# Prompt projections ahead of the expert phase, the rest of each prompt tile interleaved with expert batches on a six-slot ring

### What is the reference?

```python
x = x + gate1 * W_out(concat[SSD(h), FoX(h), ChunkMLP(h)])   # h  = RMSNorm(x)*(1+scale1)+shift1
x = x + gate2 * PEER(h2)                                     # h2 = RMSNorm(x)*(1+scale2)+shift2

def peer(h, wq, keys, u_tab, v_tab):          # 8 heads, 128 x 128 keys, 16 experts a head
    q = (h @ wq).reshape(-1, 8, 2, 128)
    s = einsum('nhid,hikd->nhik', q, keys)
    top_s, top_i = top_k(s, 16)
    cand = top_s[:, :, 0, :, None] + top_s[:, :, 1, None, :]          # 16 x 16 sums
    cidx = top_i[:, :, 0, :, None] * 128 + top_i[:, :, 1, None, :]
    best_s, best_pos = top_k(cand, 16)
    eidx = take_along(cidx, best_pos); g = softmax(best_s)
    act = gelu(einsum('nhkd,nd->nhk', u_tab[eidx], h))
    return einsum('nhk,nhkd->nd', g * act, v_tab[eidx])
```

### Which lines change?

Phase A keeps only tile 0. A new phase (A1) runs the input projections of the eight prompt tiles and stores them to DRAM (proj_x, proj_r), with the folding of the keys and the routing of tile 0 between them; the folded keys go to DRAM as well (wk_d). The ring takes over the buffer of the projection weights. A mixed phase then walks the rest of the prompt tiles in 16 segments each; after most segments every engine does its part of one expert batch (108 batches in all). The routing of prompt tiles 1 and 2 (MID) lies in this phase too, in narrow steps that read the folded keys again from DRAM. The rest of the batches (436) follow in the manner of before. The ring has six slots instead of eight, so three batches are under way; `gathered` runs on GpSimd, `peer` and `tile` below it on TensorE, `batch` and `mid` on VectorE. The cut diff:

```diff
-RING = 8
+RING = 6
...
+        proj_x = nc.dram_tensor("proj_x", [NT, P, NB * P], F32).ap()
+        proj_r = nc.dram_tensor("proj_r", [NT, P, NROW], F32).ap()
+        h2d = nc.dram_tensor("h2d", [3, P, DM], F32).ap()
+        wk_d = nc.dram_tensor("wk_d", [2 * PH, P, KD, PK], F32).ap()
+        eidx_d = nc.dram_tensor("eidx_d", [P, NSLOT // 2], U32).ap()
...
+        ring = sb("ring", [P, RING, 2 * DM])
+        h2p = sb("h2p", [P, 4, DM])
+        yout = sb("yout", [P, DM])
...
+        A1_SLOTS, R0_STEPS, R0_QUARTER, R0_CHOSEN = 5, 19, (15, 20), 25
...
+                for n in range(1, NT + 1):
+                    hTn = hTs[n % 2]
+                    pe.wait_ge(sem("a_hT_dve"), n)
+                    pe.wait_ge(sem("a_hT_act"), n)
+                    prev(pe, sem("a_xbc_out"), n - 1)
+                    for b in range(NB):
+                        for k in range(KD):
+                            mm = pe.matmul(bank[2 + b // 4][:, (b % 4) * P:(b % 4 + 1) * P], win[:, k, b * P:(b + 1) * P], hTn[:, k, :], start=(k == 0), stop=(k == KD - 1))
+                    mm.then_inc(sem("a_xbc"), 1)
+                    route(slot_of(n, 0))
+                    for q, (bk, col, w, name, free, times) in enumerate(((4, C_VFD, N_VFD, "a_vfd", "a_qk_out", n - 1), (0, C_UM, 512, "a_um", "a_z_out", n - 1),
+                                                                        (4, C_QK, 512, "a_qk", "a_vfd_out", n), (0, C_Z, 512, "a_z", "a_um_out", n))):
+                        prev(pe, sem(free), times)
+                        for k in range(KD):
+                            mm = pe.matmul(bank[bk][:, 0:w], hTn[:, k, :], win[:, k, col:col + w], start=(k == 0), stop=(k == KD - 1))
+                        mm.then_inc(sem(name), 1)
+                        if n < NT and q in (1, 2):
+                            x_turned(n + 1, q - 1)
+                        route(slot_of(n, q + 1))
...
+                    act.activation(stage[:, 512:1024], bank[0][:, :], ACT.Gelu_apprx_tanh).then_inc(sem("a_um_out"), 1)
+                    act.activation(stage[:, 0:512], bank[0][:, :], ACT.Silu).then_inc(sem("a_z_out"), 1)
...
+        NSEG = 16
+        CP_SEGS = lambda n: (1, 3, 5, 7, 9, 11, 13, 15) if n == 1 else (0, 1, 2, 3, 4, 5, 7, 8, 9, 11, 12, 13, 14, 15)
+        B_OF = lambda n: 8 + 14 * (n - 2) if n > 1 else 0
+        B_MIXED = B_OF(NT + 1) + 2
+        NBATCH = NSLOT // 4 + NT * (NSLOT // 2)
+        where = lambda b: (0, b) if b < NSLOT // 4 else (1 + (b - NSLOT // 4) // (NSLOT // 2), (b - NSLOT // 4) % (NSLOT // 2))
+        AHEAD = RING // BATCH
...
+        MID = (1, 2)
+        M_START = {1: 14, 2: 40}
+        M_STEPS = 20
+        M_CHOSEN = 12
...
+        LATE = MID[-1] + 1
+        SUM_BANK = lambda n: 0 if n >= LATE and n % 2 else 6
...
+                def tile_in(n):
+                    rows = slice((n - 1) * P, n * P)
+                    if n > 1:
+                        sp.wait_ge(sem("conv_hist"), n)
+                    sp.dma_start(xbc[:, :, 3:P + 3], proj_x[n - 1].rearrange("p (b n) -> p b n", b=NB)).then_inc(sem("t_xbc_in"), 16)
+                    if n > 1:
+                        sp.wait_ge(sem("k_norm"), n)
+                        sp.wait_ge(sem("v_copied"), n)
+                    sp.dma_start(qkv, proj_r[n - 1][:, 1024:NROW]).then_inc(sem("t_qkv_in"), 16)
+                    if n > 1:
+                        sp.wait_ge(sem("y_gated"), n)
+                        sp.wait_ge(sem("mlp_out"), n)
+                    sp.dma_start(zs[:, :], proj_r[n - 1][:, 0:512]).then_inc(sem("t_row_in"), 16)
+                    sp.dma_start(um[:, :], proj_r[n - 1][:, 512:1024]).then_inc(sem("t_row_in"), 16)
...
+                def gathered(b):
+                    n, j = where(b)
+                    for k in range(j * BATCH, (j + 1) * BATCH):
+                        at = BEFORE(n) + k
+                        if k == 0:
+                            if n == 0:
+                                pool.wait_ge(sem("route_in"), 32)
+                            elif n < LATE:
+                                pool.wait_ge(sem("m_routed"), n)
+                            else:
+                                pool.wait_ge(sem("routed"), n - LATE + 1)
                             pool.sem_inc(sem("pool_fence"), 1)
+                        pool.wait_ge(sem("slot_free"), at + 1)
                         pool.sem_inc(sem("pool_fence"), 1)
+                        pool.indirect_dma_start(ring[:, at % RING, :], None, a["uv"], bass.IndirectOffsetOnAxis(eidxs[n % 2][:, k:k + 1], 0)).then_inc(sem(f"landed{at % RING}"), 16)
+                def cp(b):
+                    for n in MID:
+                        if b == M_START[n] - 2:
+                            power(ssum[:, :], ss2m[:, :], DM, "m_sq", n, "m_rs")
+                    if b + AHEAD < NBATCH:
+                        gathered(b + AHEAD)
...
+                def peer(b):
+                    n, j = where(b)
+                    if j == 0 and n:
+                        pe.wait_ge(sem("sum_read"), n if n < LATE else n - 1)
+                    ks, last = range(j * BATCH, (j + 1) * BATCH), b == NBATCH - 1
                     pe.wait_ge(sem("dg"), BEFORE(n) + ks[-1] + 1)
                     for c in range(2):
                         for k in ks:
+                            at, sl = ROWS_OF(n, k % GROUPS(n), c), (BEFORE(n) + k) % RING
+                            bk = SUM_BANK(n) + (c if n else 0)
+                            mm = pe.matmul(bank[bk][at, :], dg[:, sl, :], ring[:, sl, DM + 512 * c:DM + 512 * c + 512],
                                            start=(k < GROUPS(n)), stop=(k >= SLOTS(n) - GROUPS(n)), tile_position=(0, at.start))
                             if c and not last:
                                 mm.then_inc(sem("slot_free"), 1)
                         if last:
                             mm.then_inc(sem("last_sum"), 1)
...
+                def cp(b):
+                    for n in MID:
+                        d = b - M_START[n]
+                        if 0 <= d < M_STEPS // 2:
+                            for step in (2 * d, 2 * d + 1):
+                                mid(n, step)
+                    peer(b)
...
+                def tile(n, seg):
+                    if seg < 2 and n > 1:
+                        out_half(n - 1, seg)
+                    elif seg == 2:
+                        pe.wait_ge(sem("lg"), n + 1)
+                        pe.wait_ge(sem("fox_out"), n)
+                        pe.matmul(bank[2][:, 0:12], upto[:, :], lg[:, :], start=True, stop=True)
+                        pe.matmul(bank[2][:, 16:28], ones[:, :], lg[:, :], start=True, stop=True).then_inc(sem("sums"), 1)
+                    elif seg == 3:
+                        pe.wait_ge(sem("seg_rhs"), n + 1)
+                        pe.wait_ge(sem("xmid_ready"), n)
+                        for c in range(2):
+                            mm = pe.matmul(bank[3 + c][:, :], after[:, :], segr[:, 512 * c:512 * c + 512], start=True, stop=True)
+                        mm.then_inc(sem("seg"), 1)
+                        pe.wait_ge(sem("conv"), n + 1)
+                        for b in range(5):
+                            mm = turn(bank[b // 3][:, (b % 3) * P:(b % 3) * P + P], xc[:, b, :])
+                        for g in range(G):
+                            r = slice(64 * g, 64 * g + 64)
+                            mm = pe.matmul(bank[g][:, 3 * P:4 * P], xc[r, 4, :], xc[r, 5, :], start=True, stop=True)
+                        mm.then_inc(sem("xtok_mm"), 1)
...
+                    elif seg == 13:
+                        weigh(n, 0)
+                        by_key(n, 2)
+                        pe.wait_ge(sem("vn"), n + 1)
+                        for g in range(4):
+                            mm = pe.matmul(bank[3][:, g * 64:g * 64 + 64], wsT[:, g, :], vn[:, g * 64:g * 64 + 64], start=True, stop=True)
+                        mm.then_inc(sem("mlp_mm"), 1)
+                    elif seg == 14:
+                        weigh(n, 1)
+                        by_key(n, 3)
+                    elif seg == 15:
+                        weigh(n, 2)
+                        weigh(n, 3)
+                        pe.wait_ge(sem("mix_y"), n + 1)
+                        for k in range(4):
+                            mm = turn(bank[0][:, k * P:(k + 1) * P], mix[:, k * P:(k + 1) * P])
...
+                def batch(b):
+                    n, j = where(b)
+                    dotted(b)
+                    if n and j == (0 if n < LATE else FINISH_AT):
+                        finish(n - 1)
+                def mid(n, d):
+                    if d == -1:
+                        dve.wait_ge(sem("m_rs"), n)
+                        dve.tensor_scalar(yout[:, :], x_even[:, :], ssum[:, 0:1], None, ALU.mult).then_inc(sem("m_xn"), 1)
+                    c, part = divmod(d - 4, 2)
+                    if 0 <= c < 4:
+                        for e in range(5 * part, 5 * part + 5):
```

(178 more changed lines are left out.)

1437 lines of the change are left out of this document (951 added, 486 removed).

### What did one profiled run look like?

How to read it: one execution, slowest core, us unless ns; L and a number is a source line. 1 busy time by engine, 2 the same in 40 slices (tenths; PEclk the granted TensorE clock), 3 DMA queues, 4 the chain that set the end, 5 groups by cost and what they waited for, 6 DMA issues and landing times.

```text
span 3636.0 us, 34059 instructions
## 1 busy us (share of the span) xinstructions
PE 2201.0 (61%) x11159; PEld 817.1 (22%) x11159; DVE 2207.3 (61%) x5414; ACT 1020.3 (28%) x3394; POOL 1376.6 (38%) x1186
## 2 busy tenths in 40 slices
PE   5999999987646644644663465456446544644333
PEld 4556666654111110101110110101011110101000
DVE  1344433436965875786587568657856865785444
ACT  1222322224232233223222322332232233223222
POOL 0000000003444454444445444544444454444553
PEclk7899999997757655665665676567557656665555
DMA  8410001036999999999999999999999999999998
GB/s 324 156 34 21 21 24 36 15 121 252 396 372 422 421 421 421 421 416 416 421 416 417 414 421 415 415 422 419 412 418 421 417 417 413 421 416 414 420 421 355
DMA packets 196658, 1219.43 MB, mean 335 GB/s; under 512 B 35712, under 2 KB 36672, under 8 KB 55936
## 3 DMA queue, kind: packets, MB, share of 16 engines
q0 software_dynamic: 156672, 1140.92, 76.0%
q1 hardware_dynamic: 39808, 76.34, 5.9%
HBM read 1205.68 MB, written 11.50 MB: 335 GB/s over the span
## 4 chain that ended last, share of the span: by engine, by line
DMA 46%; DVE 9%; PE 8%; ACT 5%; issue 5%; POOL 5%; POOLq 0%; SPq 0%; ACTq 0%; DVEq 0%
DMA shared<-in_uv,eidx_even 24%; DMA shared<-in_uv,eidx_odd 22%; PE bank L1026 6%; DVE shared L1377 6%; POOL shared L990 5%; ACT dg L1160 2%; ACT wt L1156 2%; PE bank L1038 1%; ACT ge L1153 1%; DVE eidx_odd L1336 0%; DVE eidx_even L1336 0%; PE bank L1050 0%; DVE ti L1254 0%; DVE shared L1256 0%; DVE bp L1254 0%
## 5 line engine op out<-in xcount | busy, mean ns | idle before, releaser
L1377 DVE CUSTOM_DVE_ANT_0 shared<-shared,h2p 128x1024 f32<-128x1024 f32 x1088 | 1325.4, 1222 | 883.7 <-DMA shared<-in_uv,eidx_even 482.9
L1026 PE MATMUL bank<-shared,dg 128*32 128x512 f32 x4352 | 927.8, 939 | 1345.4 <-ACT dg L1160 1345.4
L990 POOL DMA_INDIRECT shared<-in_uv,eidx_even x576 | 705.9, 1225 | 805.2 <-PE bank L1026 649.1
L990 POOL DMA_INDIRECT shared<-in_uv,eidx_odd x512 | 623.3, 1217 | 679.7 <-PE bank L1026 588.7
L1153 ACT ACTIVATE ge<-dots 128x2 f32<-128x2 f32 x544 | 110.7, 203 | 1907.6 <-DVE dots L1377 1907.4
L1026 PEld LDWEIGHTS bank<-shared,dg 128*32 128x32 f32 x4352 | 104.1, 130 | 2115.8 <-ACT dg L1160 2089.1
L1013 PE MATMUL bank<-wk,h2T 128*128 128x512 f32 x512 | 427.7, 936 | 0.0
L1160 ACT ACTIVATE dg<-four,wt 128x32 f32<-128x32 f32 x1088 | 290.2, 314 | 17.7
L393 PE MATMUL bank<-shared,hT 128*128 128x512 f32 (+3 forms) x576 | 209.2, 542 | 0.0
L1013 PEld LDWEIGHTS bank<-wk,h2T 128*128 128x128 f32 x512 | 110.8, 266 | 321.1 <-issue 321.1
L296 POOL TENSOR_SCALAR qr<-qs 128x8 f32<-128x8 f32 (+1 forms) x9 | 1.8, 197 | 405.6 <-DVE qs L747 405.6
(11 more groups left out here) (281 smaller groups left out, 2159.0 us busy)
## 6 DMA issues: line engine op xcount, KB each, us to landing
wout<-in_w_ada SPq DMA_DIRECT2D x10, 2048.0 KB, 11.4
shared<-in_w_in SPq DMA_DIRECT2D x1, 10288.0 KB, 34.8
shared<-in_uv,eidx_even POOLq DMA_INDIRECT x576, 12.5
shared<-in_uv,eidx_odd POOLq DMA_INDIRECT x512, 12.6
kh<-in_w_ada SPq DMA_DIRECT2D x2, 2048.0 KB, 13.8
wout<-in_w_out SPq DMA_DIRECT2D x1, 4096.0 KB, 13.0
xn<-in_x_prompt SPq DMA_DIRECT2D x8, 512.0 KB, 5.1
xt<-in_x_prompt SPq DMA_DIRECT2D x8, 512.0 KB, 4.3
```

What stands on the lines that cost most here:

```text
L990: pool.indirect_dma_start(ring[:, k % RING, :], None, a["uv"], bass.IndirectOffsetOnAxis(eidxs[n % 2][:, k:k + 1], 0)).then_inc(sem(f"land ...
L1026: mm = pe.matmul(bank[SUM_BANK(n) + c][at, :], dg[:, k % RING, :], ring[:, k % RING, DM + 512 * c:DM + 512 * c + 512], start=(k < GROUPS(n ...
L1377: ins = dve.tensor_tensor_reduce(ring[:, sl, 0:DM], ring[:, sl, 0:DM], h2p[:, g ^ 2, :], 1.0, 0.0, ALU.mult, ALU.add, dots[:, k:k + 1])
```

### How fast was the old version?

| | before |
|---|---|
| time, median of 3 runs | 3633.5 us |
| the profiled execution / its span | 3637.72 us / 3636.0 us |
| busy: PE, weight loads, VectorE, ScalarE, GpSimd | 61%, 22%, 61%, 28%, 38% of the span |
| gathers (software queue) | 1140.92 MB, 76.0% of 16 engines' span |
| other transfers (hardware queue) | 76.34 MB, 5.9% |
| mean granted TensorE clock | 0.7 of full speed |

### What was expected?

The prediction took the kernel to be bound by the expert gathers. First gather at 570 us, 2,232 us for 872 gathers, 20 us for the ring and about 860 us of mixed phase gave 3,680 us, range 3,520 to 3,800.

### Faster or slower?

Slower: a run takes 11.3% more time than it did.

The kernel takes 4045.6 us (median of 4 runs, 4031.35 to 4053.3) against 3633.86 us before: 1.1126 times as long, 95% interval 1.1092 to 1.1161.

What follows compares the result with a forecast made beforehand.

Steps and rivals of the forecast that it cites:

- The direction: Whole kernel: slower than before, given a chance of 0.64; faster by over 0.2% had 0.32.
- The mixed phase: Prompt tiles interleaved with 108 batches: about 105 us a tile, about 860 us with the routing of two tiles.
- the loss by the shorter ring: The 872 gathers outside the mixed phase: about 20 us more, as six slots leave only 7.6 us of landing time.
- the start of the gathers: Before the first gather: eight times 47.5 us moved out, about 100 us given back, so about 570 us instead of 851.
- The third part: Routing of two prompt tiles in the mixed phase, added to some 105 us a tile to make about 860 us.

### Why was the prediction wrong?

The direction was right; two terms of the sum were too small, and the time lies 246 us above the upper end of the range, at 4,046 us. The mixed phase was put at 860 us and took 1,079 us (+219), the loss by the shorter ring at 20 us and took 162 us (+142); the start of the gathers came 3 us early. These three are the 358 us between the sum (3,682 us) and the span (4,040 us). The 20 us for the ring were not worked out from anything.

**What sets the outcome.** The gathers start 284 us earlier, and that is lost twice. First, the interleaving hides little: the mixed phase takes 1,079 us, while its 216 gathers (108 batches of two) cost 553 us before, +526 us. With the eight tiles put first and the batches behind them, the tiles take 477 us and the batches 744 us; so only 142 us of 1,221 are hidden. The +526 us are the 477 us of the tiles, now between the gathers, and 191 us by which these batches with their routing are dearer than before, less the 142 us hidden. Second, the ring of six: the other 872 gathers cost 162 us more, 0.19 us each, and the kernel before with six slots instead of eight, and nothing else changed, takes about 207 us more, 0.19 us for each of its 1,088 gathers. -284 + 526 + 162 = +404 us, the difference of the two spans (4,040 and 3,636).

**The start of the gathers** (about 570 us predicted, from the 47.5 us that each of eight tiles leaves behind, less 100 us given back): 567 us measured. This step held; the 100 us were an estimate that no row backed, and no run takes them apart, so that they fit this well may be luck.

**The mixed phase** (about 860 us predicted, 105 us a tile: 47.5 us of tile and 4 us for each of fourteen batches): 1,079 us, 135 us a tile. The step that failed is that about a third of a batch's chain of 6 us would be hidden beside the tile. That tile and batch wait for each other was right, but both parts were too small. A tile alone takes 60 us in the new segments: its steps no longer fill TensorE, whose granted clock is 0.85 of full speed there and was 1.00 in the tile of before. The 108 batches add 602 us to the 477 us of the tiles, 5.6 us each: about what a batch costs when no tile lies beside it (2 x 2.7 us in the rest of the kernel). In tile 6 the chain of waits has 37 us of gates and sums between steps of the tile, and 59 us of the tile's own matmuls, where the same tile alone has 47 us; TensorE spent 66.7 us on them at a granted clock of 0.67 (89.5 us less 22.8 us of sums), against 44 us at 1.00 before. Busy time times clock is 44 to 45 us in both, and 44 us in the same tile alone (51.4 us at 0.86), so by this estimate the longer matmuls are the clock's.

The third part, the routing of prompt tiles 1 and 2, had only some 20 us of the 860 us (eight tiles of 105 us are 840). Its share was larger by the rows, though no run leaves it out. With the batches put behind the tiles, a batch takes 10 us where the routing is densest and 5.4 us where there is none. Interleaved, tiles 2 to 4 take 147 us on average and tiles 5 to 8 131 us, and 59 us of tile 4's chain are the routing's VectorE steps, of which tile 6's chain has none.

**What it is not.** With the gathers of the mixed phase left out the kernel takes 4,034 us and the phase 1,050 us, so transfers and late rows account for 29 us at most. With the gates and sums of the mixed phase left out, gathers and dots kept, it takes 3,840 us and the phase 869 us: these two parts are 210 us of it.

**Order alone is not the cure I took it for.** With TensorE's and ScalarE's part of a batch put one segment later I expected 3,770 us and measured 3,968 us. In its attention the tile hands over from TensorE to ScalarE and back, so a batch put later stands in the next handover. ScalarE also changes between the batch's Gelu and the tile's Exp: 47 table loads for the Gelu alone in the mixed phase, 1.28 us each, 60 us of ScalarE's time, against 3 where the same batches follow the tiles; in tile 6 six of them take 7.7 us, some 5 us of it on the chain. The Trainium skill ("ScalarE: Activation LUTs", What ACT_TABLE_LOAD costs) gives 1,283 ns for a load, which the trace shows, and a drain of 1,380 ns besides, which it does not: the load starts 0.02 us after the Exp, and the Gelu 0.02 us after the load. The Trainium skill also says ("TensorE: Matmul & The Clock Gate", Step-by-step: what each phase is for) that matmuls stay in program order and only weight loads are pulled ahead; the trace agrees, since in tile 6 the tile's next attention matmuls start at 1320.15 us, just as the sums of the batch end.

**The ring** (20 us predicted, from 12.53 us of landing time less two gathers of 2.48 us, 7.6 us, which I took as room enough): 162 us. The step that failed is that a gather would land in those 7.6 us. In the kernel before with six slots the landing time fell only to 9.0 to 9.3 us, the 7.4 us of dots, gates, sums and gather issue stayed, and the turn of six takes 16.5 us, 2.75 us a gather instead of 2.48. What the transfers move fell from 415 to 387 GB/s over the expert phase.

**What stays open.** The 869 us that remain without gates and sums are still 392 us above the tiles alone. VectorE is busy for 637 us of them, and there tiles 2 to 4, which carry most of the routing of tiles 1 and 2, take 125 to 143 us where tiles 5 to 8 take 86 to 104 us; the routing was not taken out by itself. How much the lower clock alone costs the phase was read from the rows and not tried either.

### What carries over to other kernels?

Two chains interleaved in the program order of the same engines hid little of each other here, because the second's work stood between handovers of the first: count, for each segment, whether it does, and price it there at its full latency, not at its busy time. Before such a change, measure the first chain alone and the second alone: here 477 and 744 us, and their sum of 1,221 us was nearer to the 1,079 us that came out than the forecast of 860 us. Price small work that is moved along, as the routing here, by itself. A ring is priced by its turn: the part outside the transfer (7.4 us) did not shrink with fewer slots, so try the shorter ring in the old kernel first; that one run shows 207 us.

### What did the runs show of the hardware?

- A busy share near 1 does not mean that the transfers are at their best: with six slots the transfer engines show 0.98 and move 387 GB/s, with eight 1.01 and 415 GB/s. The landing time of a 1 MB gather fell only from 12.5 to about 9 us when two of eight slots were taken away.
- The granted TensorE clock in tile 6 was 1.00 before, with TensorE busy for 44 of 47.5 us, 0.86 in its new segments alone, with 51 of 63 us, and 0.67 in the mixed phase, with 89.5 of 129 us. 1.00 is 2.4 GHz; 0.86 and 0.67 are means of stretches that change between 2.4 and 1.2 GHz. The tile's own matmuls took 44, 51 and 66.7 us: interleaving made the old work slower as well.
